# Where the per-head norm is done in two attention stages of a six-layer network: behind the attention loop, or in steps between its later items

**Profiler page.** The page is one execution under the profiler, slowest core; times in us unless marked ns, Lnnn a source line. Parts: engine busy times, 40 slices in busy tenths (PEclk is TensorE's granted clock), DMA queues, the critical chain, the costliest instruction groups (busy, mean ns, idle before and its releaser), DMA issues.

```text
span 2584.6 us, 43745 instructions
## 1 busy us (share of the span) xinstructions
PE 2387.6 (92%) x18398; PEld 2273.1 (88%) x18398; DVE 1744.2 (67%) x2880; ACT 1222.4 (47%) x1916; POOL 383.5 (15%) x370
## 2 busy tenths in 40 slices
PE   2999979999999799997999899999998999997998
PEld 1998979999989799986999778999998999876997
DVE  4775868877758777765766677765787755564444
ACT  3454445555544454544544455444645434445443
POOL 1020140011201410100300203102002201103101
PEclk9999989999999899988999999999999999998999
DMA  7664757766648667752577413774732754322552
GB/s 283 220 225 151 278 196 261 275 247 216 213 158 284 222 246 291 259 197 106 216 274 288 152 66 142 277 283 180 276 116 99 289 200 163 115 82 78 200 180 82
DMA packets 74110, 522.32 MB, mean 202 GB/s; under 512 B 8214, under 2 KB 8250, under 8 KB 12730
## 3 DMA queue, kind: packets, MB, share of 16 engines
q1 hardware_dynamic: 73914, 519.53, 55.6%
HBM read 518.45 MB, written 1.05 MB: 201 GB/s over the span
## 4 chain that ended last, share of the span: by engine, by line
PE 83%; DVE 6%; ACT 3%; POOL 3%; DMA 2%; issue 2%; SPq 0%; POOLq 0%; DVEq 0%; ACTq 0%
PE banks_b L455 16%; PE banks_b L456 16%; PE banks_b L457 16%; PE banks_a L601 5%; PE banks_a L599 5%; PE banks_a L600 5%; PE banks_b L490 2%; PE banks_b L491 2%; PE banks_b L492 2%; PE banks_b L473 2%; PE banks_b L474 2%; PE banks_b L479 1%; DVE w L1738 1%; DMA raw<-in_w_mg 1%; DMA raw<-in_w_ada 1%
## 5 line engine op out<-in xcount | busy, mean ns | idle before, releaser
L1738 DVE TENSOR_TENSOR w<-raw,w 128x1024 fp32r<-128x1024 f32 (+1 forms) x716 | 840.8, 1215 | 409.4 <-ACT w L1184 408.8
L455 PE MATMUL banks_b<-h,w 128*128 128x256 f32 x3208 | 926.2, 289 | 28.9 <-POOL h L2485 16.5
L456 PE MATMUL banks_b<-h,w 128*128 128x256 f32 x3208 | 915.5, 285 | 0.0
L457 PE MATMUL banks_b<-h,w 128*128 128x256 f32 x3208 | 915.2, 285 | 0.0
L1184 ACT ACTIVATE w<-raw 128x1024 fp32r<-128x1024 f32 (+1 forms) x716 | 693.4, 1018 | 337.5 <-PE banks_a L601 104.9
L455 PEld LDWEIGHTS banks_b<-h,w 128*128 128x128 f32 x3208 | 623.7, 194 | 36.1 <-issue 22.6
L456 PEld LDWEIGHTS banks_b<-h,w 128*128 128x128 f32 x3208 | 624.0, 195 | 3.0 <-issue 2.9
L457 PEld LDWEIGHTS banks_b<-h,w 128*128 128x128 f32 x3208 | 623.7, 194 | 0.0
L1755 DVE CUSTOM_DVE_ANT_0 raw<-raw,c_rows 128x1024 f32<-128x1024 f32 x288 | 382.1, 1363 | 34.4 <-DMA raw<-in_w_ada 19.4
L599 PE MATMUL banks_a<-y,w 128*128 128x256 f32 x1056 | 299.8, 284 | 0.0
L601 PE MATMUL banks_a<-y,w 128*128 128x256 f32 x1056 | 298.8, 283 | 0.0
(11 more groups left out here) (358 smaller groups left out, 3397.8 us busy)
## 6 DMA issues: line engine op xcount, KB each, us to landing
raw<-in_ada_w SPq DMA_DIRECT2D x96, 1024.0 KB, 5.0
raw<-in_ffn_in SPq DMA_DIRECT2D x88, 1024.0 KB, 4.9
raw<-in_w_ada SPq DMA_DIRECT2D x48, 1024.0 KB, 4.9
raw<-in_w_up SPq DMA_DIRECT2D x44, 1024.0 KB, 4.9
raw<-in_ffn_out SPq DMA_DIRECT2D x44, 1024.0 KB, 4.9
raw<-in_w_in SPq DMA_DIRECT2D x40, 1024.0 KB, 4.9
raw<-in_w_mg SPq DMA_DIRECT2D x24, 1024.0 KB, 5.1
raw<-in_w_down SPq DMA_DIRECT2D x22, 1024.0 KB, 4.9
```

The lines of the kernel that those rows point to most:

```text
L455: pe.e.matmul(out, w[:, k, 0, c], act[:, k0 + k, 0, :], start=(k == 0), stop=False)
L456: pe.e.matmul(out, w[:, k, 0, c], act[:, k0 + k, 1, :], start=False, stop=False)
L457: m = pe.e.matmul(out, w[:, k, 1, c], act[:, k0 + k, 0, :], start=False, stop=(k == kts - 1))
L1738: dve.e.tensor_tensor(lo, raw, hi.bitcast(F32), ALU.subtract).then_inc(*up("dve_w_lo", t, z))
```

**Starting point.**

| what | value |
|---|---|
| time, median of 3 runs | 2587.68 us (2585.83 to 2588.8) |
| profiled execution, own time | 2586.35 us |
| its span in the trace | 2584.6 us |
| PE busy | 2387.6 us, 92% of the span |
| DVE busy | 1744.2 us, 67% |
| ACT busy | 1222.4 us, 47% |
| POOL busy | 383.5 us, 15% |
| mean granted clock of PE | 0.963 of full speed |
| chain that ended last | PE 83%, DVE 6%, ACT 3%, POOL 3%, DMA 2% |

**Computes.**

```python
def head_rms_norm(h, w, eps=1e-6):
    hf = h.astype(F32_2)
    return hf * lax.rsqrt(jnp.mean(hf * hf, -1, keepdims=True) + eps) * w.astype(F32_2)
...
def mlstm_mixer(h, w_in, b_gate, norm_w, w_out):
...
    o = jax.nn.sigmoid(proj[..., 2 * qk + vw:2 * qk + 2 * vw]).reshape(bsz, seq, A_HEADS, A_DV)
...
    y = head_rms_norm(hs, norm_w.reshape(A_HEADS, A_DV)) * o
    return y.reshape(bsz, seq, vw).astype(w_out.dtype) @ w_out
...
def diff_mixer(h, positions, lam_init, w_in, lam_vec, norm_w, w_out):
...
    out = head_rms_norm(out, norm_w) * (1.0 - lam_init)
    return out.reshape(bsz, seq, w).astype(w_out.dtype) @ w_out
```

**Change tried.** In both stages the norm of pair k is cut into its steps, and `between` places these in later iterations of `attend`, which runs a few iterations longer on each engine (2 on PE, 3 on ACT, 4 on DVE). In mLSTM the square of pair k is in iteration 6 + 2k (ACT), the mean (PE) and the root (ACT) in 7 + 2k, the scaling (DVE) in 8 + 2k, the rounding into `y` (ACT) in 9 + 2k. In differential attention these are 8 + 4k, 9 + 4k, 10 + 4k and 11 + 4k, and the squares and roots lie in two buffers of their own (`squares`), since rotary embedding still uses `rope_tmp` there.

The output gate of mLSTM is evicted from PSUM by ACT as exp(-x) instead of being copied by DVE; DVE then adds 1 and takes the reciprocal (`gate`), in iterations 7 to 10. The Sigmoid and two loads of function tables fall away. In the other stages `between` is written as a function instead of a table, with the same order of instructions.

```diff
@@ tensor program, mlstm
-                attend(("mlstm",), 8, scores, ..., between)
-                head_norm(("mlstm",), 8, 2)
+                def between(i):
+                    if i in (1, 3):
+                        v_piece(2 + i // 2)
+                    if 5 <= i < 9:
+                        g_piece(i - 5)
+                    if 7 <= i < 15 and i % 2:
+                        head_square(("mlstm",), (i - 7) // 2, 2, scratch)
@@ scalar program, mlstm
-                attend(("mlstm",), 8, lambda i: i % 2 + 1, weigh, q.pt, out, between)
-                for j in range(4):
-                    act.wait_ge(*at("dve_out", "mg2", j))
-                    act.e.activation(pair(q.g, j), pair(q.g, j), ACT.Sigmoid).then_inc(*up("act_step", "m_gate", j))
-                exp_set()
-                head_norm(("mlstm",), t1, 8, 2, 1e-6, ...)
+                    if 6 <= i < 10:
+                        evict(pair(q.g, i - 6), ("mg2", i - 6), ACT.Exp, scale=-1.0)
+                    if 6 <= i < 14 and i % 2 == 0:
+                        head_square(tag, t1, (i - 6) // 2, lambda t: ("mlstm", 2 * (t // 2) + 1), [free] * 2)
+                    if 7 <= i < 15 and i % 2:
+                        k = (i - 7) // 2
+                        head_root(tag, k, rope_tmp[k % 2][:, 0, :], 1e-6, 0.5, ...)
+                    if i >= 9 and i % 2:
+                        head_out(tag, t1, (i - 9) // 2, ("y", 0), 0)
@@ vector program, mlstm
-                    evict(pair(q.g, j), "mg2", j)
+                def gate(j):
+                    g = pair(q.g, j)
+                    after(("act_out", "mg2", j))
+                    dve.e.tensor_scalar(g, g, 1.0, None, ALU.add).then_inc(*up("dve_step", "m_gate_less", j))
+                    after(("dve_step", "m_gate_less", j))
+                    dve.e.reciprocal(g, g).then_inc(*up("dve_step", "m_gate", j))
...
+                    if 5 <= i < 9:
+                        piece_begins("mg2", i - 5)
+                    if 7 <= i < 11:
+                        gate(i - 7)
+                    if i >= 8 and i % 2 == 0:
+                        head_norm_pair(("mlstm",), t1, (i - 8) // 2, 2, ...)
@@ diff: tensor, scalar, vector program
+                    if 9 <= i < 25 and i % 4 == 1:
+                        head_square(("diff",), (i - 9) // 4, 1, scratch, q.squares)
...
+                    if 8 <= i < 24 and i % 4 == 0:
+                        head_square(tag, t1, (i - 8) // 4, lambda t: ("diff", 2 * t + 1), [free] * 2, q.squares)
+                    if 9 <= i < 25 and i % 4 == 1:
+                        head_root(tag, k, flat(q.squares[k % 2]), 1e-6, 1.0, ...)
+                    if i >= 11 and i % 4 == 3:
+                        head_out(tag, t1, (i - 11) // 4, ("y", 3), 0)
...
+                    if i >= 10 and i % 4 == 2:
+                        head_norm_pair(("diff",), t1, (i - 10) // 4, 1, lambda t: col("diff_norm"), None, 1.0 - LAM_INIT, q.squares)
```

More of the change, by code:

```diff
@@ L408, in build @@
             pt = c.many(3, S)
+            squares = c.tile_sets(2, 2)
         def halves(t):
@@ L642, in head_mean, with head_square, attend @@
                 bank.freed = [("dve_step", "head_center", *tag, k)]
-            def head_square(tag, k, width, ring):
+            def head_square(tag, k, width, ring, squares=rope_tmp):
                 pe.wait_ge(*at("act_square", *tag, k))
-                bank = means(tag, flat(rope_tmp[k % 2]), k, "square", width, ring)
+                bank = means(tag, flat(squares[k % 2]), k, "square", width, ring)
                 bank.freed = [("act_step", "head_ln", *tag, k)]
[L649 to L654, removed]
+            def attend(tag, n, scores, blocks, p, pt, values, value_freed, score_freed, between=None, more=0):
+                for i in range(n + 4 + more):
                     if i < n:
@@ L1346, in head_root, with attend @@
                 act.e.activation(sq, sq, ACT.Exp, scale=-0.5).then_inc(*up("act_step", "head_root", *tag, k))
-            def attend(tag, n, blocks, weigh, pt, out, between={}):
-                for i in range(n + 5):
+            def attend(tag, n, blocks, weigh, pt, out, between=None, more=0):
+                for i in range(n + 5 + more):
                     m = i - 3
@@ L1493, in mixed_out, with between @@
                         round_tile(h[:, t, 0, :], t1[:, t, :], "mixed", l, t)
-                between = {2 * c + 1: (lambda c=c: ahead("mg", l, c, 0)) for c in range(4)}
-                between.update({2 * c + 2: (lambda c=c: gates_out(0, c, ACT.Identity)) for c in range(4)})
+                def between(i):
+                    if i < 8 and i % 2:
+                        ahead("mg", l, i // 2, 0)
+                    if 2 <= i < 9 and i % 2 == 0:
+                        gates_out(0, i // 2 - 1, ACT.Identity)
                 attend(("fox", l), 8, lambda i: i % 2 + 1, weigh, q.pt, out, between)
@@ L1594, in out, with between @@
                         round_tile(y[:, n, 0, :], t1[:, n, :], "y", 1, n)
-                attend(("swa",), 32, lambda i: i % 2 + 1, weigh, q.pt, out, {8 * j - 5: (lambda j=j: q_piece(j)) for j in range(1, 4)})
+                def between(i):
+                    j, n = divmod(i + 5, 8)
+                    if 1 <= j < 4 and n == 0:
+                        q_piece(j)
+                attend(("swa",), 32, lambda i: i % 2 + 1, weigh, q.pt, out, between)
             def hgrn():
```

118 lines of the change are left out of this document (65 added, 53 removed).

**Estimate beforehand.** PE, busy 92% of the span, was taken to lose time only where it waits on short steps at both stages' ends: 2586.35 - 7.2 (mLSTM) - 11.5 (differential attention) = 2567.65, so 2568 us; range 2556 to 2576.

**Outcome.** The edit saved 0.56% of the run time.

The changed kernel takes 2573.16 us (median of 4 runs, 2572.3 to 2574.14), the kernel before 2588.05 us beside it (2585.83 to 2588.8). The ratio is 0.9944, 95% interval 0.9932 to 0.9956: 14.9 us faster, where the prediction had 2568 us. The profiled execution took 2572.3 us, 14.05 less than that of before; 18.7 were forecast. Apart from the gate and the table loads the work is the same: PE's busy time is 1.3 us longer, DVE's 14.6 us (first part of the page, before in the earlier trace rows).

The account below looks back on a forecast made before the run.

Parts of the forecast that it names:

- the likeliest case alone: Both stages: reciprocal 3.0 to 4.0 us, differential attention gaining 10 to 13 us, time 2563 to 2571 us; chance 0.45.
- the upper slope: mLSTM gate on DVE, rival: 8.0 ns a column (2 to 8 columns), reciprocal 4.2 us, time 2570 us; chance 0.25.
- the lower slope: mLSTM gate on DVE: reciprocal priced at 5.6 ns a column (1 to 8 columns), 3.0 us over 512 columns.
- the two ends: Ends of mLSTM and differential attention, where PE waits on short steps: gains of 7.2 and 11.5 us claimed.
- PE gets its last tile 6.78 us after that: End of mLSTM: from the square of pair 3 at 1212.95, PE's last tile follows 6.78 us later, at 1219.7.
- the mean of pair 1 moves PE's scores by 1.0 again: Differential attention loop: pair 1's mean on PE delays its scores by 1.0 us, ahead of the look of item 15.
- The cheap reciprocal: mLSTM gate on DVE, rival: reciprocal costs the same as an addition, 0.43 us, time 2557 us; chance 0.14.
- The loop swallows the norm: Differential attention, rival: steps still run one behind another, 1.5 of 16.9 us remain, 2578 us; chance 0.09, both stages 0.05.
- the sign given for it: Differential attention, profile after: look of item 15 two to four microseconds later after the loop's pieces than before.

Follow-up runs that it names:

- the dearer gate: Changed kernel with three reciprocals in a row instead of one for mLSTM gate piece 2, the result being the same; 2577.86 us, ratio 0.9959.
- the later gates: Changed kernel with mLSTM gate pieces 2 and 3 moved on DVE to right ahead of pairs 2 and 3, nothing added or removed; 2567.43 us, ratio 0.992.

**Why the prediction was right, and where it was off.**

- **The number.** 2573.16 us lies in the range, but not in the 2563 to 2571 given for the likeliest case alone. That the prediction also named 2573, for the upper slope with some 8 us in differential attention, is luck: the reciprocal was near the lower slope, and most of what was missing in that stage went to PE's clock.
- **The place of the gain** was right: the two ends, nothing else that depends on the change. Sum 18.7 us against 14.05 in the profiles. That PE is full behind both places was shown for mLSTM only the earlier trace rows; before the change PE is also busy for all of 2347.5 to 2353.5, at clock 1.00.
- **mLSTM, reciprocal.** 3.35 us against 3.6, between the two slopes of the earlier trace rows, near the lower one (3.0). The rule of the Trainium skill that I set beside it ("VectorE: DVE Perf Modes", section "Walkthrough: the 8-slice pipeline in each mode") gave an estimate of 4.3 us; the measurement decides against that size. That DVE's list sets the pace is shown by the dearer gate (6.8 us for 6.7 of reciprocal). Downwards this holds for a part only: without the gate's 15.6 us on DVE the stage is 9.0 us shorter.
- **mLSTM, the failed term: "PE gets its last tile 6.78 us after that".** That figure was read where the engines had nothing else to do. It was 9.2 us: 1.3 us more for the scaling of pair 3 beside POOL's rests of tiles 4 to 6, which had not met it before, and 1.1 us more for the last rest beside DVE's products. The wait added behind the norm took back just the 1.1; with the later gates, where POOL is idle, pair 3 takes 1.7 us again. The earlier square (1.5 us) paid for part of it. The Trainium skill has the rule ("SBUF — State Buffer", section "Who interferes with whom"): a DVE instruction with two inputs in SBUF and a GpSimd instruction that reads SBUF exclude each other for their whole length. The traces agree: POOL's 1.83 us is its 0.73 plus 1.10, and the DVE product that starts beside it takes 1.22. I had not weighed it.
- **mLSTM, the order.** I priced the gates where they stood and did not ask what DVE does at the end: it waited 1.83 us for the root of pair 3. Moving two gates behind pair 1 is worth 5.0 us without taking anything away.
- **Differential attention, the size** was right as long as the clock holds: 11.3 us in five kernels against 11.5, in part by luck. The look of item 15 was 2.75 us late in the forecast; it is 10.60 - 10.21 = 0.4 us late against that of item 11, which itself is 2.3 us late (2310.50 - 2296.61 = 13.89 us behind the mark, 11.62 before), together 2.7. The step from there to the square was too short (8.93 us against 7.7: I counted each mean at 1.0 us, pair 2's took 2.08, and beside POOL's rests the last operation of `settle` took 0.83 us instead of 0.48); the last pair, 6.0 us with a faster mean against 6.97, made up for most of it.
- **Differential attention, the failed step: "the mean of pair 1 moves PE's scores by 1.0 again".** It took PE at full clock for granted inside the loop, as it was before. In both profiles of the changed kernel the clock is 0.50 over 6.8 us there: 3.1 us between the looks and 0.9 at the last mean, 4.0 together, which is the whole of 11.3 - 7.2.
- **The rivals.** The cheap reciprocal and the upper slope were both wrong in price. "The loop swallows the norm" was wrong. That the loop of differential attention is stretched by more than 6 us, named as what would make the prediction wrong, nearly happened: behind the mark the look of item 15 came 5.8 us later (2316.36 - 2288.77 against 2318.45 - 2296.62). So the sign given for it, two to four microseconds, did not come.

**What to carry to other kernels.**

A chain that is hidden behind other work no longer has its own old length: ask for each step which engine now runs beside it, DVE beside POOL above all. Where a list of one engine is the bound, look first at what stands in it ahead of a result that others wait for, and put what only the last consumer needs into the gaps further back. Compare stages between fixed marks: here that separates effects of 1 us which the times of whole runs cannot.

**What the hardware showed that I had not expected.**

- PE's granted clock fell to half (the lower of its two levels, 1.2 of 2.4 GHz) in both profiles of one kernel and in none of five others that have the same instructions there and a wait of 0.46 to 0.47 us ahead of them; one of these comes to them 0.13 us earlier in the trace. It cost 4.0 of 11.3 us. These runs show that it does so, not why.
- DVE and POOL held each other up without a semaphore between them, so that it is too strong to say of these two that the engines meet only at semaphores. A DVE operation of 0.42 us took 0.95, one of 0.48 took 0.91, and a POOL rest of 0.73 took 1.83, each beside the other engine's work; the same operations kept their short times in the kernels that moved one away from the other.
- A reciprocal of 128x512 costs 3353 ns on DVE, 6.5 ns a column, 7.8 times the 428 ns of a scalar operation of that size.
